# Moving the FFN's weights, gate tiles and most activation parts to low on-chip addresses

### What is the reference?

```python
def reference(x, ..., w_out, norm2_g, ffn_up, ffn_conv, ffn_down, rel_bias, final_g):
    ...
    x = x + jnp.einsum('bsm,md->bsd', mix, w_out[l])
    h = rmsnorm(x, norm2_g[l])
    u = causal_dwconv(jnp.einsum('bsd,df->bsf', h, ffn_up[l]), ffn_conv[l])
    u_gate, u_val = jnp.split(u, 2, axis=-1)
    x = x + jnp.einsum('bsf,fd->bsd', jax.nn.silu(u_gate) * u_val, ffn_down[l])
    return rmsnorm(x, final_g)
```

### What does the change do?

Small tensors (`cst`, `ob`, `tok`, `gate` and others) go to the top of memory. The first four split head outputs (`first_mix`) are allocated first in their stage, directly above the projections' tiles. In the FFN every tile has a fixed row of 1 KB: `f_hi` in rows 0 to 7, `f_lo` in 32 to 39, `g` in 96 to 123, ten of the fourteen `y` parts at other rows below 124, parts 0, 8, 6 and 7 from 124 to 155, and `x1` and `blk` above. The two halves of the tokens change roles in the seven products, so that the two high and the two low columns of the sums swap too. The numbers and shapes of the matmuls, and the order of the work, stay.

```diff
-        cst = sb(ctx, "cst", [P, N_CST, P])
...
+        def at_top(name, shape, dt=F32):
+            top[0] -= -(-4 * math.prod(shape[1:]) // 32) * 32
+            return nc.alloc_sbuf_tensor_at(name, shape, dt, offset=top[0])
+
+        cst = at_top("cst", [P, N_CST, P])
...
         with ExitStack() as c4, nc.Block() as block:
+            first_mix = sb(c4, "first_mix", [P, MIX_FIRST, 2, SEQ], F32R)
...
-            first_mix = nc.alloc_sbuf_tensor_at("first_mix", [P, MIX_FIRST, 2, SEQ], F32R, offset=-(-nc.sbuf_base // 32) * 32)
...
-        x1 = sb(c5, "x1_t", [P, KT, SEQ])
-        f_hi, f_lo = sb(c5, "w_hi_far", [P, FAR, QW], F32R), sb(c5, "w_lo_far", [P, FAR, QW], F32R)
-        blk = sb(c5, "w_raw_far", [P, 5, 2 * QW])
+        ROW = 4 * HALF
+        F_HI, F_LO, G_ROW, HIGH, ROWS = 0, 32, 96, 124, 156
+        PART_ROW = (124, 24, 16, 8, 72, 56, 140, 148, 132, 64, 80, 88, 40, 48)
+
+        def at_row(name, shape, row, dt=F32):
+            return nc.alloc_sbuf_tensor_at(name, shape, dt, offset=h_at + row * ROW)
+
+        y = at_row("y_parts", [P, ROWS, HALF], 0, F32R)
+        f_hi, f_lo = at_row("w_hi_far", [P, FAR, QW], F_HI, F32R), at_row("w_lo_far", [P, FAR, QW], F_LO, F32R)
+        g = at_row("ffn_g", [P, 7, 2, SEQ], G_ROW, F32R)
+        t3f = at_row("t3_raw", [P, 2, 4, HALF], G_ROW + 12)
+        x1 = at_row("x1_t", [P, KT, SEQ], ROWS)
+        blk = at_row("w_raw_far", [P, 5, 2 * QW], ROWS + 2 * KT)
...
-        g = sb(c5, "ffn_g", [P, 7, 2, SEQ], F32R)
...
-        y = nc.alloc_sbuf_tensor_at("y_parts", [P, 14, 4, 2, HALF], F32R, offset=h_at)
...
         Y11, Y12, Y21, Y22, T1, T2, T3, T4 = (8, 0), (9, 1), (2, 4), (3, 5), (6, 7), (10, 11), (9, 1), (12, 13)
-        PAIR_AT = (8, 0, 2, 4)
+        PAIRS = ((9, 8), (1, 0), (3, 2), (5, 4))
+        LAST_PARTS = (3, 2, 1, 5, 10, 11)
+
+        def part_of(a):
+            return y[:, PART_ROW[a]:PART_ROW[a] + 8, :].rearrange("p (k h) n -> p k h n", h=2)
+
...
-                        x = y[:, moving[half], kt]
+                        x = part_of(moving[half])[:, kt]
...
-                copy_out(act, ug[:, 0:HALF], A[:, 0:HALF])
+                copy_out(act, ug[:, ONE], A[:, 0:HALF])
...
-                nc.vector.scalar_tensor_tensor(dst, x1[:, d, col:col + HALF], g2[:, d:d + 1], minus, ALU.mult, ALU.subtract)\
+                nc.vector.scalar_tensor_tensor(dst, x1[:, d, cols], g2[:, d:d + 1], minus, ALU.mult, ALU.subtract)\
```

More of the change, by code:

```diff
@@ L124, in program @@
         w_lo = sb(ctx, "w_lo", [P, RING, QW], F32R)
-        cst = sb(ctx, "cst", [P, N_CST, P])
-        eps_t = sb(ctx, "eps_t", [P, 1])
-        one_t = sb(ctx, "one_t", [P, 1])
+        top = [nc.sbuf_top]
+        def at_top(name, shape, dt=F32):
+            top[0] -= -(-4 * math.prod(shape[1:]) // 32) * 32
+            return nc.alloc_sbuf_tensor_at(name, shape, dt, offset=top[0])
+        cst = at_top("cst", [P, N_CST, P])
+        eps_t = at_top("eps_t", [P, 1])
+        one_t = at_top("one_t", [P, 1])
         bank = [ctx.enter_context(nc.psum_tensor(f"bank{i}", [P, QW], F32)) for i in range(8)]
@@ L130, in program @@
         ident, ones = cst[:, K_ID, :], cst[:, K_ONE, :]
-        ob = [sb(ctx, f"head_out{g}", [P, SEQ]) for g in range(NSA_G)]
+        ob = [at_top(f"head_out{g}", [P, SEQ]) for g in range(NSA_G)]
         mix_d = nc.dram_tensor("mix_scratch", (KT, P, SEQ), F32).ap()
@@ L248, in filler @@
             return fill
-        tok = sb(ctx, "tok", [P, DN_H, 5, TB])
-        r_row, r_col = sb(ctx, "rms_row", [P, SEQ]), sb(ctx, "rms_col", [P, TB])
-        gate = sb(ctx, "gate", [P, 3 * NSA_H, TB])
+        tok = at_top("tok", [P, DN_H, 5, TB])
+        r_row, r_col = at_top("rms_row", [P, SEQ]), at_top("rms_col", [P, TB])
+        gate = at_top("gate", [P, 3 * NSA_H, TB])
         in_small = sem("in_small")
@@ L1145, in program @@
             gs = sb(c4, "nsa_gates", [P, 3 * NSA_G, TB])
-            first_mix = nc.alloc_sbuf_tensor_at("first_mix", [P, MIX_FIRST, 2, SEQ], F32R, offset=-(-nc.sbuf_base // 32) * 32)
+            assert nc.sbuf_base <= top[0]
             MIX = [mix_tile(kt) for kt in range(KT)]
@@ L1591, in program @@
         STEPQ, N_STEP = 18, CG * (N_GROUP - 1)
-        c5 = ctx.enter_context(ExitStack())
-        x1 = sb(c5, "x1_t", [P, KT, SEQ])
-        f_hi, f_lo = sb(c5, "w_hi_far", [P, FAR, QW], F32R), sb(c5, "w_lo_far", [P, FAR, QW], F32R)
-        blk = sb(c5, "w_raw_far", [P, 5, 2 * QW])
+        ROW = 4 * HALF
[3 more added lines that the diff above has]
+            return nc.alloc_sbuf_tensor_at(name, shape, dt, offset=h_at + row * ROW)
@@ new lines, in program, with behind @@
+        y = at_row("y_parts", [P, ROWS, HALF], 0, F32R)
[4 more added lines that the diff above has]
+        blk = at_row("w_raw_far", [P, 5, 2 * QW], ROWS + 2 * KT)
+        far_end = [h_at + (ROWS + 2 * KT + 20) * ROW]
+        def behind(name, shape):
+            offset = far_end[0]
+            far_end[0] += -(-4 * math.prod(shape[1:]) // 32) * 32
+            assert far_end[0] <= top[0]
+            return nc.alloc_sbuf_tensor_at(name, shape, F32, offset=offset)
@@ L1596, in program @@
         raw_far.append(blk[:, 0:4, :].rearrange("p (s x) n -> p s (x n)", s=2))
         BX11, BX12, BX21, BX22, BD = (blk[:, i, :] for i in range(5))
[L1598 to L1601, removed]
-        g = sb(c5, "ffn_g", [P, 7, 2, SEQ], F32R)
-        t3_at = g_at + 3 * 2 * SEQ * 4
-        t3f = nc.alloc_sbuf_tensor_at("t3_raw", [P, 2, 4, HALF], F32, offset=t3_at)
@@ L1605, in program @@
-        y = nc.alloc_sbuf_tensor_at("y_parts", [P, 14, 4, 2, HALF], F32R, offset=h_at)
-        t1f, t2f, t4f = (nc.alloc_sbuf_tensor_at(f"t{n}_raw", [P, 2, 4, 2, HALF], F32, offset=h_at + 8 * 4 * HALF * pos)
-                         for n, pos in ((1, 6), (2, 10), (4, 12)))
+        g2, fg = behind("n2_g", [P, KT]), behind("fin_g", [P, KT])
+        fwg = behind("ffn_wg", [P, 2, 6 * GT])
+        p5, ones_f = behind("ffn_p5", [P, HALF]), behind("ffn_ones", [P, P])
+        t1f, t2f, t4f = (at_row(f"t{n}_raw", [P, 2, 4, 2, HALF], PART_ROW[part]) for n, part in ((1, 6), (2, 10), (4, 12)))
@@ L1608, in program @@
         Y11, Y12, Y21, Y22, T1, T2, T3, T4 = (8, 0), (9, 1), (2, 4), (3, 5), (6, 7), (10, 11), (9, 1), (12, 13)
-        PAIR_AT = (8, 0, 2, 4)
+        PAIRS = ((9, 8), (1, 0), (3, 2), (5, 4))
+        LAST_PARTS = (3, 2, 1, 5, 10, 11)
+        def part_of(a):
+            return y[:, PART_ROW[a]:PART_ROW[a] + 8, :].rearrange("p (k h) n -> p k h n", h=2)
         H2A = GT
         def h2(d, part):
-            a = PAIR_AT[d // 4]
-            return y[:, a:a + 2, d % 4, part, :]
+            a, e = (PART_ROW[n] + 2 * (d % 4) + part for n in PAIRS[d // 4])
+            return y[:, a:e + 1:e - a, :]
@@ L1762, in program @@
             ug, uv, low = (cst[:, 4 * i:4 * i + 4, :].rearrange("p c n -> p (c n)") for i in range(3))
-            UG1_LOW, UV1_LOW, UV0_LOW = flat[:, 1:6:4, :], flat[:, 3:6:2, :], flat[:, 2:5:2, :]
+            ONE, TWO = slice(HALF, SEQ), slice(0, HALF)
+            UG_TWO_LOW, UV_TWO_LOW, UV_ONE_LOW = flat[:, 0:5:4, :], flat[:, 2:5:2, :], flat[:, 3:6:2, :]
             us = (ug, uv)
@@ L1791, in last_weights @@
                 a, k = (q - FAR) // 2, 2 * ((q - FAR) % 2)
-                return tuple(y[:, a, k + part].rearrange("p h n -> p (h n)") for part in range(2))
+                return tuple(part_of(LAST_PARTS[a])[:, k + part].rearrange("p h n -> p (h n)") for part in range(2))
             def first_up_pe(pe):
@@ L1982, in step_act @@
                 act.wait_ge(q_used, q(7))
-                copy_out(act, UG1_LOW, halves(A))
+                copy_out(act, UG_TWO_LOW, halves(A))
                 step_hi(act, st, 11)
@@ L2001, in step_act @@
                 act.wait_ge(c_v, st.at(3, 5))
-                copy_out(act, UV1_LOW, halves(A))
+                copy_out(act, UV_TWO_LOW, halves(A))
                 act.wait_ge(conv_v7, st.at(2, 9))
@@ L2007, in step_act @@
                 act.wait_ge(q_used, q(18))
-                copy_out(act, UV0_LOW, halves(A))
+                copy_out(act, UV_ONE_LOW, halves(A))
             def step_lo(dve, j):
@@ L2103, in step_dve @@
                 dve.wait_ge(cp_a, st.at(5, 7))
-                added(dve, ug[:, 0:HALF], PB[2][:, 0:HALF])
-                corner(dve, ug[:, 0:HALF], PB[2][:, HALF:])
+                added(dve, ug[:, ONE], PB[2][:, 0:HALF])
+                corner(dve, ug[:, ONE], PB[2][:, HALF:])
                 step_lo(dve, 12)
@@ L2116, in step_dve @@
                 dve.wait_ge(cp_a, st.at(5, 8))
-                added(dve, ug[:, HALF:], low[:, HALF:])
-                added(dve, ug[:, HALF:], PB[3][:, 0:HALF])
-                corner(dve, ug[:, HALF:], PB[3][:, HALF:])
+                added(dve, ug[:, TWO], low[:, TWO])
+                added(dve, ug[:, TWO], PB[3][:, 0:HALF])
+                corner(dve, ug[:, TWO], PB[3][:, HALF:])
                 dve.wait_ge(c_v, st.at(3, 5))
@@ L2128, in step_dve @@
```

(22 more changed lines are left out.)

### What does the profiler show before the change?

The page is one execution under the profiler, slowest core; times in us unless marked ns, Lnnn a source line. Parts: engine busy times, 40 slices in busy tenths (PEclk is TensorE's granted clock), DMA queues, the critical chain, the costliest instruction groups (busy, mean ns, idle before and its releaser), DMA issues.

```text
span 2506.8 us, 35524 instructions
## 1 busy us (share of the span) xinstructions
PE 2456.6 (98%) x13242; PEld 2075.0 (83%) x13242; DVE 1817.0 (72%) x2985; ACT 1144.2 (46%) x2097; POOL 20.9 (1%) x32
## 2 busy tenths in 40 slices
PE   8999999999999999999999999999999999999997
PEld 5888888777888667887888888888888888888887
DVE  6676666543364575338788888888888888888887
ACT  5444434333243454225555555555555555555553
POOL 0000000000000000000000000000000000000003
PEclk9999999999999999999999999999999999999999
DMA  4421122223244124213333333333333333333332
GB/s 171 152 72 51 54 71 71 74 74 109 110 151 162 42 84 152 86 65 104 106 102 105 102 101 102 101 102 103 110 109 107 106 108 105 101 103 108 102 108 87
DMA packets 75662, 252.86 MB, mean 101 GB/s; under 512 B 10192, under 2 KB 14416, under 8 KB 63740
## 3 DMA queue, kind: packets, MB, share of 16 engines
q1 hardware_dynamic: 75516, 250.91, 30.0%
HBM read 242.97 MB, written 13.15 MB: 102 GB/s over the span
## 4 chain that ended last, share of the span: by engine, by line
PE 54%; DVE 1%; issue 0%; ACT 0%; DVEq 0%; ACTq 0%
PE bank L1848 18%; PE bank L1829 15%; PE bank L1834 10%; PE bank L1809 4%; PE bank L1833 3%; PE bank L1832 3%; PE bank L1877 1%; DVE x_t L2394 1%; DVE x_t L2385 0%; DVE rms_row L2389 0%; PE bank L2248 0%; DVE x_t L2043 0%; ACT rms_row L2347 0%; PE bank L1816 0%; DVE head_out L2024 0%
## 5 line engine op out<-in xcount | busy, mean ns | idle before, releaser
L1627 ACT ACTIVATE w_hi_far<-w_raw_far 128x512 fp32r<-128x512 f32 x756 | 476.5, 631 | 567.8 <-PE bank L1834 241.5
L1834 PE MATMUL bank<-y_parts,w_lo_far 128*128 128x256 f32 x2240 | 626.2, 280 | 0.0
L1633 DVE TENSOR_TENSOR w_lo_far<-w_raw_far,w_hi_far 128x512 fp32r<-128x512 f32 x756 | 512.9, 688 | 151.9 <-ACT w_hi_far L1627 146.4
L1829 PE MATMUL bank<-y_parts,w_hi_far 128*128 128x512 f32 x1600 | 564.9, 392 | 0.0
L233 PE MATMUL bank<-h_hi,w_hi 128*128 128x512 f32 x1056 | 448.4, 425 | 10.5 <-DVE w_lo L193 8.7
L1834 PEld LDWEIGHTS bank<-y_parts,w_lo_far 128*128 128x128 f32 x2240 | 421.0, 188 | 6.2
L1848 PE MATMUL bank<-ffn_g,w_hi_far 128*128 128x512 f32 x1280 | 424.6, 392 | 0.0
L233 PE MATMUL bank<-h_lo,w_hi 128*128 128x512 f32 x1056 | 417.3, 395 | 0.0
L233 PE MATMUL bank<-h_hi,w_lo 128*128 128x512 f32 x1056 | 416.3, 394 | 0.0
L1829 PEld LDWEIGHTS bank<-y_parts,w_hi_far 128*128 128x128 f32 x1600 | 300.4, 188 | 66.0
L193 DVE TENSOR_TENSOR w_lo<-w_raw,w_hi 128x512 fp32r<-128x512 f32 x312 | 204.1, 686 | 180.2 <-ACT w_hi L184 178.7
(11 more groups left out here) (325 smaller groups left out, 2907.8 us busy)
## 6 DMA issues: line engine op xcount, KB each, us to landing
w_raw_far<-in_ffn SPq DMA_DIRECT2D x167, 512.0 KB, 3.9
w_raw<-in_weights SPq DMA_DIRECT2D x77, 1024.0 KB, 4.9
w_raw_far<-in_ffn SPq DMA_DIRECT2D x162, 256.0 KB, 3.7
w_raw_far<-in_weights SPq DMA_DIRECT2D x8, 1024.0 KB, 4.8
x_t<-in_x_t SPq DMA_DIRECT2D x7, 1024.0 KB, 9.7
bias_rows<-bias_row SPq DMA_DIRECT2D x10, 512.0 KB, 7.5
mix_scratch<-head_out SPq DMA_DIRECT2D x14, 256.0 KB
nsa_tab<-bias_rows SPq DMA_DIRECT2D x6, 448.0 KB, 6.2
```

Source lines behind the costliest of these rows:

```text
L1627: nc.scalar.activation(f_hi[:, act_q.n % FAR, :], src, ACT.Copy).then_inc(hi_done, 1)
L1633: nc.vector.tensor_tensor(f_lo[:, s, :], src, f_hi[:, s, :].bitcast(F32), ALU.subtract).then_inc(lo_done, 1)
L1829: nc.tensor.matmul(both, w_h, x.rearrange("p h n -> p (h n)"), start=new, stop=last, skip_group_check=True)
L1834: m = nc.tensor.matmul(main, w_l, x[:, 0, :], start=False, stop=last, skip_group_check=True)
```

### How fast was the old version?

| | before |
|---|---|
| time, median of 3 | 2503.77 us |
| span of the profiled execution | 2506.8 us |
| PE busy (matmul) | 2456.6 us, 98% |
| PEld busy (weight load, overlaps PE) | 2075.0 us, 83% |
| DVE busy (VectorE) | 1817.0 us, 72% |
| ACT busy (ScalarE) | 1144.2 us, 46% |
| PE's share of the chain that ended last | 54% |

### What happened to the run time?

About level: a run takes 0.34% more time than it did.

The kernel after takes 2512.81 us (median of six runs, 2511.75 to 2514.24) against 2503.5 us before in the same comparison: a ratio of 1.0034, 95% interval 1.0024 to 1.0044. It is 9.3 us slower, where 19 us less were forecast.

A forecast was written before the change was run, and what follows sets the result against it. TensorE was taken to bound the kernel where the change acts; 0.48 us less a step, 19 us over 40 steps, plus 2 to 3 us elsewhere, with a little taken off, gave 2485 us, range 2472 to 2497.

The forecast's parts named there:

- TensorE bounds the stage: Middle of the FFN: TensorE is busy 580 of 580 us, so only closer matmul starts can shorten it.
- the reading of the price: Projections and FFN: reading operands high in memory costs every matmul time, some 7 ns per 512-column matmul in the projections.
- what the matmuls of a step were to cost: FFN step: 48 down matmuls and 40 pairs lose 0.16 + 0.32 = 0.48 us; 40 steps lose 19 us.
- Pairs, forecast to gain: FFN steps: a pair of 512 and 256 columns goes from 348 to 340 ns, 0.32 us a step.
- narrow ones, put at nothing: FFN steps: the 48 narrow matmuls on the four parts that stay high keep their time, 117.5 ns each.
- The warning: FFN steps: narrow matmuls were never seen with both operands low, so a little was taken off the gain.
- Down quarters, forecast to fall: FFN steps: a down matmul, 230 ns with both operands high, loses 3.3 ns; 48 a step give 0.16 us.
- The first up-projections: Start of the FFN: together with the output projection, they should give 2 to 3 us more.
- The output projection: Output projection: together with the first up-projections, it should give 2 to 3 us more.
- The rival: FFN steps: VectorE and ScalarE writes beside streamed parts add 4 ns to each of 7040 matmuls, 2532 us; slower: 0.05.

### Why was the prediction wrong?

The main cause: the change, besides moving tiles, made the FFN's weights and activation parts start at the same place within 1,024 bytes, where the weights had started 160 bytes earlier. At equal places a 256-column matmul in a run of such starts every 120.0 ns (24 in 2.88 us) instead of every 117.5 (2.82 us), and a pair of 512 and 256 columns takes 351 ns (eight in 2.81 us) instead of 348 (2.78 us). 40 steps grew from 1223.0 to 1235.0 us, 6.2 us of it in pairs and 5.3 in narrow matmuls, and the kernel from 2503.5 to 2512.81 us. Shown from both sides: with the weights shifted to equal places by 160 free bytes, and every tile in its old half, the old kernel took 2514.27 us; with the old 160 bytes put back for most parts, and every tile in its new half, the new one took 2504.02 us.

- That TensorE bounds the stage was right. It is busy 580 of 580 us after too, at the full clock, and VectorE fell from 504.8 to 501.4 us there, with fewer matmuls to feed.
- The step that failed is the reading of the price. In the old trace a 512-column matmul took 227 ns with both operands at the bottom, and some 7 ns more where the moving operand, the split head outputs, lay high. The prediction put this down to height. Those tiles also differ from the weights in where they start within 1,024 bytes, which the rows that were read can't tell from height. With all operands at the bottom, but the high parts of the activations and the weights 64 bytes apart, the same projections took 234.6 ns a matmul. And with the weights high and at equal places, the old kernel's first up-projections fell from 90.9 to 88.1 us, just as in the new kernel.
- The second failed step is what the matmuls of a step were to cost. The prediction carried 227 ns for 512 columns over to a pair by columns, 340 ns instead of 348, and left the 48 narrow matmuls at their 117.5 ns, because their parts stay high. Pairs, forecast to gain 12.8 us in 40 steps, lost 6.2; narrow ones, put at nothing, lost 5.3. In a run of one width at equal places a matmul costs its columns and a fixed piece: 226.7 and 120.0 ns differ by 106.7 for 256 columns, one column a cycle at 2.4 GHz, and leave 13.3 ns each. With that split the narrow matmuls of the old kernel, at 117.5 ns, were already cheaper than the low layout praised for wide ones would make them, which could have been suspected beforehand. The warning was in the prediction's own words, that no narrow matmul had been seen with both operands low, and it took off only a little.
- Down quarters, forecast to fall from 230 to 227 ns a matmul (6.4 us in 40 steps), stayed: twelve matmuls take 2.765 us on the mean of all quarters, against 2.761. Why they don't reach the 226.7 ns of a longer run isn't shown. The first up-projections gained 2.8 us, within the 2 to 3 that were forecast for them and the output projection together, but for another reason than height; they are a run of wide matmuls alone. The output projection's own share isn't shown.
- The rival, that the writes of VectorE and ScalarE beside the streamed parts slow TensorE down, is not the cause. With those writes in the lower half as in the new kernel, 160 bytes gave the time back. Nor do the writes matter at the new offset: in the old kernel with 160 free bytes, narrow matmuls of the steps start every 119.9 ns both while split weights are being written and while none are, and in the old kernel every 117.3 and 117.2 ns. And in the last group, after the last weights are written, 48 narrow matmuls take 5.76 us in the new kernel, with weights and gate tiles at equal places, against 5.65 in the old one, with 192 bytes between them.
- The Trainium skill, in "SBUF — State Buffer", section "Who interferes with whom", gives TensorE two independent read ports, one for the moving operand and one for weight loads, and says that it never waits on anyone. The runs do not show a port; they show that the spacing of the same 24 matmuls went from 2.82 to 2.88 us by where the two operands start against each other, which the page does not state.

What stays open: why an offset makes runs of wide matmuls dearer and runs of narrow ones cheaper, what else sets the spacing, and which offset is best. The same offset gave 117.5 and 113.3 ns for narrow matmuls of one kernel's last group, so what ran before counts as well. Between offsets that differ by 512 bytes no difference shows: the blocks of a weight quarter that follow each other lie 512 bytes apart, and narrow matmuls on them all start 120 ns apart in the new kernel. The runs tried few offsets between weights and parts (0, -128 and -160 bytes for nearly all parts, and a mixture from -160 to +32). Why a pair at equal places takes 351 ns, and not the 226.7 + 120.0 of its members, isn't explained either; the pairs are the larger part of the loss, so the split into columns and a fixed piece bears on the smaller part alone.

### What carries over to other kernels?

Where TensorE has no gap, compare starts of matmuls, by width and by neighbours, between kernels that differ only in addresses; a move of tiles always changes their offsets to each other as well, so try the offset by itself, with a few free bytes, before a new layout is built on a difference between two regions. A rate seen on one width is not carried to another by columns: split it into streamed columns and a fixed piece, check both against a row of the other width, and take the price of widths in turn from a row of such pairs. Runs of wide matmuls alone wanted weights and moving operand at equal places here, while runs of narrow ones and pairs of both did not, so an offset that is good for one stage is tried anew in the next.

### What did the runs show of the hardware?

- The start of one operand against the other is worth up to 3.5% of a wide matmul (234.6 against 226.7 ns) and 2% of a narrow one (120.0 against 117.5). Moving all of TensorE's operands in the FFN by 32 bytes together changed nothing (2512.26 against 2512.81 us, eight pairs 2.81 us both).
- With weights and parts at equal places, the half in which the weights lie hardly mattered: 24 narrow matmuls took 2.88 us with weights high and 2.88 with weights low, eight pairs 2.82 and 2.81.
- Narrow matmuls with their own weight loads ran at 120.0, 117.3 and 113.3 ns each, 108 in a row in the last group, in three kernels with the same matmuls in the same order and other addresses: weights 0, 352 and 320 bytes past the moving operand within 1,024.
- The Trainium skill, in "TensorE: Matmul & The Clock Gate", section "Wait — 56ns, not 53.3ns?", has a warm matmul of 512 columns start 215.7 ns after the one before. In these runs, where every matmul has its own weight load, the lowest steady spacing of 512 columns is 226.7 ns.
